# SwiGLU in three VectorE operations per half, and the transposes of the activations at other places among the grains

## The chip, the cores and the metric

The kernel runs on one core of a Trainium2 chip. The metric is the device time of one execution in microseconds (us). Before the change the median of three runs is 2194.89 us (2194.12 to 2195.54).

## What is computed

One layer of a hybrid decoder (a recurrent head group and a pooling group) for 1024 prompt tokens and 32 sample tokens, then a mixture of experts: the top 4 of 32 experts for each token. The change lies almost wholly in the experts. Cut to what matters (D_FF = D_MODEL = 1024, SWIGLU_LIMIT = 7, SWIGLU_ALPHA = 1.702):

```python
def moe(h, w_router, b_router, w_gu, b_gu, w_down, b_down):
    ...
    xs = hf[tok_sorted]
    gu = lax.ragged_dot(xs, w_gu, group_sizes) + b_gu[e_sorted]
    gate = jnp.minimum(gu[:, :D_FF], SWIGLU_LIMIT)
    up = jnp.clip(gu[:, D_FF:], -SWIGLU_LIMIT, SWIGLU_LIMIT)
    act = gate * jax.nn.sigmoid(SWIGLU_ALPHA * gate) * (up + 1.0)
    out = lax.ragged_dot(act.astype(w_down.dtype), w_down, group_sizes) + b_down[e_sorted]
    out = out * probs.reshape(-1)[order][:, None].astype(out.dtype)
```

## The kernel before

**Two stages.** mixing() does everything up to the router and lasts until about 654 us of the profiled execution. experts() follows. It goes over a table of items, and each item is 128 token rows of one expert, some with a tail of 32 or 64 further rows of the same expert. The table is made at run time. In the profiled execution there are 33 items: 17 without a tail, 12 with a tail of 32 rows and 4 with one of 64. Each item loads its expert's weights, 12 chunks of 1 MB (raw), on SP's queue.

**Precision.** Each matrix is split into two parts: ScalarE copies a grain of the weights into hi (split_hi, L2371), and VectorE subtracts it from raw into lo (split_lo, L2459). The rows and the activations are split in the same way (xs by L2375 and L2463, aT by L2383 and L2506). TensorE makes three products for one: hi by hi, hi by lo, lo by hi. hi and lo are rings of RING = 8 grains.

**An item on TensorE.** 16 up grains (up_grain, L2235 to L2238) and 8 down grains (down_grain, L2170 to L2174) of six matmuls of 128x512 each. ORDER gives the up grains: the first eight alternate between half 0 and half 1 of the 1024 columns, the next four belong to half 0, the last four to half 1. So half 0 of gate and up is complete after the 12th up grain and half 1 after the 16th. They accumulate in PSUM banks pg[u][b] (u: gate or up, b: half). bias() starts these banks (L2228, which is therefore the first TensorE instruction of each item). SwiGLU then makes act1 ("actm" in the trace) from a half, transpose_act turns it on TensorE into bank pt[0] (L2165), and ScalarE and VectorE split it into aT. transpose_rows does the same for the rows of the next item (L2159, bank pt[1]). After the up grains the order is: transposes of half 0, those of the tail, those of the next rows' first half, down grains 0 and 1, transposes of half 1, down grain 2, transposes of the rows' second half, down grains 3 to 7.

**SwiGLU.** swiglu(i, b) is four VectorE operations of 128x512: clamp gate (L2473), clamp up (L2474), gate times the routing weight times the sigmoid (L2477), times (up + 1) (L2483). The sigmoid is ScalarE's (squash, L2379) and reads the clamped gate. swiglu_tail does the same for a tail (L2493 to L2501, sigmoid L2397).

**What sets the order.** Every engine runs its own list in order. Semaphores tie them: "lo" (a split grain is there), "used" (TensorE is done with a grain, so its place in the ring is free), "act", "aT", "alo" for the activations. On VectorE the list of an item is: the splits up to the third down grain, SwiGLU of the tail, SwiGLU of half 0, two splits, the low part of aT, SwiGLU of half 1, the low part of the next rows, two splits, the low part of aT, of the rows, one split, then the first eight grains of the next item. ScalarE's list has the same shape; after the first six grains of the next item it copies the output y out of PSUM (L2422, L2424), and in items with a tail the tail's output before them (y_t, L2416). GpSimd gathers the rows and adds y to the sum in HBM by indirect DMA.

**Bias.** mixing() loads b_gu (L1052), GpSimd splits it into three bf16 parts (L1785, L1789) and stores them in HBM (L1793); experts() loads them in one DMA (L2000).

## Time and profile before

| | us |
|---|---|
| median of three runs | 2194.89 |
| span of the profiled execution | 2192.6 |
| start-up and mixing() | 0 to about 654 |
| expert items | 665.9 to about 2140 |
| after the last item | about 2140 to 2192.6 |

| items of the profiled execution (numbered from 0) | length, us |
|---|---|
| without tail, behind one without (14, 15, 16, 21, 25, 28, 29, 30) and item 2 | 36.8 |
| item 0 | 42.25 |
| without tail, behind one with a tail (9, 20, 27; 13) | 37.8; 37.5 |
| the same where a new group of six starts (6, 18, 24) | 38.9 |
| tail of 32 rows (3, 4, 5, 7, 8, 11, 17, 19, 22, 23, 26) | 49.1 |
| item 1 (tail of 32) | 53.75 |
| tail of 64 rows (10, 12, 31, 32) | 59.6 to 59.9 |

The length of an item is the distance between the first L2228 of two items. Busy times are shares of the span. In a timeline a row gives start, length, engine, line, operation, tiles and count; in brackets stands the idle time of the engine ahead of it and what ended that.

### The profile page before, as it was taken

The numbers are of one execution on the slowest core, as the hardware profiler recorded it, in microseconds if no ns is written. First come the engines' busy times: TensorE is split into PE (matmuls) and PEld (weight loads), VectorE is DVE, ScalarE is ACT, GpSimd is POOL, SyncE is SP. The second block draws the span as 40 slices with busy tenths as digits, with TensorE's granted clock in tenths as the row PEclk, the third lists the DMA queues.
The fourth block names the chain that finished last, engine by engine and source line by source line (L and its number), as shares of the span: only waits on it lengthen the run. The fifth ranks groups of instructions, "written<-read, shape, count | busy, mean of one in ns | idle before, by whom it ended". The sixth has DMA issues, their size and how long they took to land.

```text
span 2192.6 us, 38702 instructions
## 1 busy us (share of the span) xinstructions
PE 2059.1 (94%) x11946; PEld 1503.0 (69%) x11947; DVE 1621.2 (74%) x2213; ACT 1279.9 (58%) x1717; POOL 784.6 (36%) x997
## 2 busy tenths in 40 slices
PE   6998999999958999999999999999999999999995
PEld 4996766666647676676666677767676676777552
DVE  4533456666668687787777689988897798899667
ACT  3632443334316676676765568767776676877544
POOL 3224345555623233223331323433232233334124
PEclk7999999999969999999999999999999999999997
DMA  9767511211268787898887789999898898999665
GB/s 343 232 222 267 170 49 51 68 49 54 87 229 330 264 316 281 293 351 289 278 310 255 260 294 375 364 341 331 290 370 324 287 339 333 345 359 390 243 226 180
DMA packets 154530, 572.25 MB, mean 261 GB/s; under 512 B 22560, under 2 KB 41773, under 8 KB 120165
## 3 DMA queue, kind: packets, MB, share of 16 engines
q1 hardware_dynamic: 127405, 511.87, 62.1%
q0 software_dynamic: 25520, 56.53, 10.6%
q10 hardware_dynamic: 1552, 3.13, 0.4%
q8 instruction: 34, 0.56, 0.1%
q14 instruction: 19, 0.16, 0.0%
HBM read 521.36 MB, written 50.29 MB: 261 GB/s over the span
## 4 chain that ended last, share of the span: by engine, by line
PE 53%; DVE 6%; issue 6%; ACT 4%; DVEq 1%; DMA 0%; ACTq 0%; POOLq 0%
PE pg L2235 9%; PE pg L2236 9%; PE pg L2238 9%; PE py L2194 6%; PE py L2170 4%; PE py L2171 4%; PE py L2174 4%; PE pg L2208 3%; DVE lo L2459 3%; ACT hi L2371 2%; PE pt L2165 1%; PE pg L2228 1%; DVE pair L2477 1%; DVE pair L2473 1%; ACT sigm L2379 1%
## 5 line engine op out<-in xcount | busy, mean ns | idle before, releaser
L2235 PE MATMUL pg<-hi,xs 128*128 128x512 f32 x1056 | 429.4, 407 | 0.0
L2236 PE MATMUL pg<-lo,xs 128*128 128x512 f32 x1056 | 411.8, 390 | 0.0
L2459 DVE TENSOR_TENSOR lo<-spare,hi 128x1024 fp32r<-128x1024 f32 x264 | 306.3, 1221 | 85.2 <-ACT hi L2371 82.2
L2459 DVE TENSOR_TENSOR lo<-w_out,hi 128x1024 fp32r<-128x1024 f32 x272 | 312.4, 1220 | 59.2 <-ACT hi L2371 59.1
L2238 PE MATMUL pg<-hi,xs 128*128 128x512 f32 x1056 | 325.5, 389 | 0.0
L2459 DVE TENSOR_TENSOR lo<-raw,hi 128x1024 fp32r<-128x1024 f32 x264 | 314.1, 1220 | 7.1
L2371 ACT ACTIVATE hi<-spare 128x1024 fp32r<-128x1024 f32 x264 | 260.2, 1050 | 43.7 <-PE pg L2238 43.7
L2371 ACT ACTIVATE hi<-raw 128x1024 fp32r<-128x1024 f32 x264 | 271.0, 1053 | 25.1 <-PE pg L2238 24.2
L2371 ACT ACTIVATE hi<-w_out 128x1024 fp32r<-128x1024 f32 x272 | 265.5, 1050 | 32.4 <-SPq L2002 28.0
L2235 PEld LDWEIGHTS pg<-hi,xs 128*128 128x128 f32 x1056 | 198.3, 188 | 72.7 <-DVE lo L2459 13.3
L2170 PE MATMUL py<-hi,aT 128*128 128x512 f32 x528 | 218.8, 414 | 12.1 <-ACT aT L2383 5.5
L2238 PEld LDWEIGHTS pg<-hi,xs 128*128 128x128 f32 x1056 | 198.2, 188 | 42.1
L2236 PEld LDWEIGHTS pg<-lo,xs 128*128 128x128 f32 x1056 | 198.5, 188 | 39.2
L2171 PE MATMUL py<-lo,aT 128*128 128x512 f32 x528 | 207.9, 394 | 0.0
L2132 POOL DMA_INDIRECT moe_rows<-actm,now x33 | 99.8, 3023 | 266.5 <-ACT actm L2424 266.5
L2174 PE MATMUL py<-hi,aT 128*128 128x512 f32 x528 | 175.7, 394 | 1.8 <-DVE aT L2506 1.8
L2127 POOL DMA_INDIRECT moe_rows<-pair,now_u x16 | 23.6, 1475 | 324.1 <-ACT pair L2416 324.1
L2170 PEld LDWEIGHTS py<-hi,aT 128*128 128x128 f32 x528 | 99.9, 189 | 50.3 <-DVE lo L2459 18.1
L657 PE MATMUL X<-w_out,mixT 128*128 128x512 f32 x256 | 121.6, 601 | 2.0 <-issue 2.0
L2174 PEld LDWEIGHTS py<-hi,aT 128*128 128x128 f32 x528 | 99.4, 189 | 26.5 <-DVE aT L2506 4.8
L2379 ACT ACTIVATE sigm<-pair 128x512 f32<-128x512 f32 x66 | 41.8, 633 | 123.7 <-DVE pair L2473 123.7
L2171 PEld LDWEIGHTS py<-lo,aT 128*128 128x128 f32 x528 | 100.2, 190 | 17.1
(487 smaller groups left out, 3646.2 us busy)
## 6 DMA issues: line engine op xcount, KB each, us to landing
w_out<-in_w_gu SPq DMA_DIRECT2D x136, 1024.0 KB, 6.9
spare<-in_w_gu SPq DMA_DIRECT2D x132, 1024.0 KB, 10.3
raw<-in_w_down SPq DMA_DIRECT2D x132, 1024.0 KB
ada_w<-in_w_ada SPq DMA_DIRECT2D x4, 2048.0 KB
spare<-in_w_ada SPq DMA_DIRECT2D x4, 2048.0 KB
moe_rows<-small SPq DMA_DIRECT2D x9, 512.0 KB, 6.7
w_v<-in_w_in SPq DMA_DIRECT2D x2, 2048.0 KB, 17.4
w_i<-in_w_in SPq DMA_DIRECT2D x2, 2048.0 KB, 18.6
```

Source lines behind the costliest of these rows:

```text
L657: last = pe.matmul(bank[:, :], mixT[:, kt * P:(kt + 1) * P], w_out[:, kt, n * 512:(n + 1) * 512], start=(kt == 0), stop=(kt == KT - 1))
L2132: pool.indirect_dma_start(scratch["acc"][:, :], bass.IndirectOffsetOnAxis(ap=now[:, 1:2], axis=0), y[:, :], None, compute_op=ALU.add).then ...
L2170: pe.matmul(py[n][:, :], aT[:, kt, 0, :], hi[q % RING][:, n, :], start=(kt == 0), stop=False)
L2171: pe.matmul(py[n][:, :], aT[:, kt, 0, :], lo[q % RING][:, n, :], start=False, stop=False)
L2174: return pe.matmul(py[n][:, :], aT[:, kt, 1, :], hi[(GU + kt) % RING][:, n, :], start=False, stop=(kt == KT - 1))
L2194: last = pe.matmul(py[u][g * T:(g + 1) * T, :], xs_t[:, kt * T:(kt + 1) * T], raw[kt][:, part(T, u), g * W:(g + 1) * W], start=False, stop ...
L2208: last = pe.matmul(pg[1][0][n * T:(n + 1) * T, 0:W], aT_t(T)[:, c, g * T:(g + 1) * T], raw[KT + kt // 2][:, kt % 2, n * W:(n + 1) * W], st ...
L2235: pe.matmul(pg[u][b][:, :], xs[:, kt, 0, :], wh[:, u, :], start=False, stop=False)
L2236: pe.matmul(pg[u][b][:, :], xs[:, kt, 0, :], wl[:, u, :], start=False, stop=False)
L2238: last = pe.matmul(pg[u][b][:, :], xs[:, kt, 1, :], wh[:, u, :], start=False, stop=(kt == KT - 1))
L2371: act.activation(hi[q % RING][:, :, :], grain(q % GRAINS), ACT.Copy).then_inc(s["hi"], 1)
L2459: dve.tensor_tensor(lo[q % RING][:, :, :], grain(q % GRAINS), hi[q % RING][:, :, :].bitcast(F32), ALU.subtract).then_inc(s["lo"], 1)
```

## The change

SwiGLU becomes three VectorE operations per half. The bias of up is raised by 1 when the bias is split, so that clamping up between -6 and 8 gives up + 1 at once (first operation). ScalarE's sigmoid reads the unclamped gate from PSUM, as soon as the grains are used. The second operation reads the gate from PSUM too, takes the minimum with 7 and multiplies by the sigmoid; the third takes the minimum with GLU_LIMIT = 7 sigmoid(11.914) and multiplies by up + 1. The routing weight moves to the copies of y and y_t on ScalarE, as a scale for each partition. bias() waits for "glu" in place of "up".

TensorE transposes half 0 (and the tail) ahead of the last up grain; those of half 1 stand behind three down grains in place of two, and those of the rows' second half behind down grain 3 in place of ahead of it. ScalarE and VectorE take the last down grain's split ahead of these rows.

The bias is held in another order of rows, so that its upper half is a run of partitions: four DMAs load it, one GpSimd operation adds 1, and three DMAs read it back in experts().

```diff
@@ -15,6 +15,7 @@
+import math
 from contextlib import ExitStack
...
@@ -51,6 +52,7 @@
 ALPHA = 1.702
+GLU_LIMIT = LIMIT / (1.0 + math.exp(-ALPHA * LIMIT))
 EPS = 1e-6
...
@@ -728,7 +730,7 @@
             last.then_inc(s["cT_ps"], 1)
-            pe.wait_ge(s["small_in"], 48)
+            pe.wait_ge(s["small_in"], 32)
             pe.transpose(T0[:, 0:3 * H], small[0:3 * H, :], ident[0:3 * H, 0:3 * H]).then_inc(s["cols_ps"], 1)
...
@@ -1049,7 +1051,8 @@
             act.dma_start(small[2 * H:3 * H, :], a["pool_scale"].rearrange("o (h p) -> (o h) p", p=P)).then_inc(s["small_in"], 16)
-            act.dma_start(bias_f, a["b_gu"][0].rearrange("e (c n) -> (e c) n", n=HW)).then_inc(s["small_in"], 16)
+            for c in range(2 * FF // HW):
+                act.dma_start(bias_f[c * E:(c + 1) * E, :], a["b_gu"][0][:, c * HW:(c + 1) * HW]).then_inc(s["bias_in"], 16)
             act.dma_start(n1[:, :], a["norm1"].broadcast_to([P, D])).then_inc(s["rows_in"], 16)
...
@@ -1779,8 +1782,10 @@
             pool.wait_ge(s["cnt"], 1)
-            pool.wait_ge(s["small_in"], 48)
-            done = 9
+            pool.wait_ge(s["bias_in"], 64)
+            pool.tensor_scalar(bias_f[2 * E:, :], bias_f[2 * E:, :], 1.0, 1.0, ALU.mult, ALU.add).then_inc(s["c0"], 1)
+            done = 10
+            pool.wait_ge(s["c0"], done)
             for j, part in enumerate(bias_parts):
...
@@ -1790,7 +1795,7 @@
             for j, part in enumerate(bias_parts):
-                pool.dma_start(scratch["bias"][j * E:(j + 1) * E, :].rearrange("e (c n) -> (e c) n", n=HW), part).then_inc(s["list_out"], 16)
+                pool.dma_start(scratch["bias"][j], part).then_inc(s["list_out"], 16)
             pool.memset(reset[:, :], 1.0).then_inc(s["c0"], 1)
...
@@ -1997,7 +2002,8 @@
             sp.dma_start(table[:, :], scratch["table"].rearrange("i c -> (i c)").unsqueeze(0)).then_inc(s["table"], 16)
-            sp.dma_start(bgu[0:PARTS * E, :], scratch["bias"]).then_inc(s["b_in"], 16)
+            for j in range(PARTS):
+                sp.dma_start(bgu[j * E:(j + 1) * E, :].rearrange("e (c n) -> e c n", n=HW), scratch["bias"][j].rearrange("(c e) n -> e c n", e=E)).then_inc(s["b_in"], 16)
             for c in range(KT):
...
@@ -2223,7 +2229,7 @@
                     pe.wait_ge(s["y_t"], i + 1)
-                pe.wait_ge(s["up"], i * 2 + 1 + b)
+                pe.wait_ge(s["glu"], i * 2 + 1 + b)
                 for u in range(2):
...
@@ -2274,24 +2280,24 @@
                             last.then_inc(s["gt_mm"], 1)
+                    if q == GU - 1:
+                        transpose_act(i, 0)
+                        if tail:
+                            tail_act(i, tail)
                     up_grain(i, q)
...
-                transpose_act(i, 0)
-                if tail:
-                    tail_act(i, tail)
                 transpose_rows(i + 1, 0)
...
                 for kt in range(FOOT):
-                    if kt == 2:
-                        transpose_act(i, 1)
-                    if kt == 3:
-                        transpose_rows(i + 1, 1)
                     if tail and kt == 0:
...
                         down_tail(i, 0, tail)
+                    if kt == 3:
+                        transpose_act(i, 1)
                     down_grain(i, kt)
+                transpose_rows(i + 1, 1)
                 pe.wait_ge(s["aT"], i * 2 + 2)
...
@@ -2316,7 +2322,7 @@
             run_in(10)
-            pe.wait_ge(s["b_in"], 16)
+            pe.wait_ge(s["b_in"], 16 * PARTS)
             pe.wait_ge(s["table"], 16)
...
@@ -2375,8 +2381,11 @@
             def squash(i, b):
-                act.wait_ge(s["gate"], i * 2 + b + 1)
-                act.activation(sig[:, :], gate[:, :], ACT.Sigmoid, scale=ALPHA).then_inc(s["sig"], 1)
+                wait_used(act, i, (GU - 4 if b == 0 else GU) - 1)
+                act.wait_ge(s["glu"], i * 2 + b + 2)
+                if b == 0:
+                    act.wait_ge(s["glu_t"], i + 1)
+                act.activation(sig[:, :], pg[0][b][:, :], ACT.Sigmoid, scale=ALPHA).then_inc(s["sig"], 1)
...
@@ -2393,8 +2402,9 @@
                 if tail:
-                    act.wait_ge(s["gate_t"], i + 1)
-                    act.activation(sig[:, 0:per_group(tail)], gate[:, 0:per_group(tail)], ACT.Sigmoid, scale=ALPHA).then_inc(s["sig_t"], 1)
+                    act.wait_ge(s["gt_mm"], i + 1)
+                    act.wait_ge(s["glu"], i * 2 + 2)
+                    act.activation(sig[:, 0:per_group(tail)], py[0][:, 0:per_group(tail)], ACT.Sigmoid, scale=ALPHA).then_inc(s["sig_t"], 1)
                 squash(i, 0)
...
@@ -2407,21 +2417,24 @@
                 act_cols(i, 1)
+                split_hi(i, GU + 7)
                 rows_hi(i + 1, 1)
-                split_hi(i, GU + 7)
                 if tail:
...
                     T, W = tail, per_group(tail)
+                    weight = now_t if T == TAILS[0] else now_u
+                    act.wait_ge(s["now"], i + 1)
                     for n in range(P // T):
-                        last = act.activation(pair[0:T, n * W:(n + 1) * W], pg[1][0][n * T:(n + 1) * T, 0:W], ACT.Copy)
+                        last = act.activation(pair[0:T, n * W:(n + 1) * W], pg[1][0][n * T:(n + 1) * T, 0:W], ACT.Copy,
+                                              scale=weight[n * T:(n + 1) * T, 2:3].bitcast(F32))
                     last.then_inc(s["y_t"], 1)
...
                 act.wait_ge(s["y_mm0"], i + 1)
-                act.wait_ge(s["y_out"], i * 32 + 32)
-                act.activation(y[:, 0:512], py[0][:, :], ACT.Copy).then_inc(s["y0"], 1)
+                act.wait_ge(s["now"], i + 1)
+                act.activation(y[:, 0:512], py[0][:, :], ACT.Copy, scale=now[:, 2:3].bitcast(F32)).then_inc(s["y0"], 1)
                 act.wait_ge(s["y_mm1"], i + 1)
-                act.activation(y[:, 512:1024], py[1][:, :], ACT.Copy).then_inc(s["y1"], 1)
+                act.activation(y[:, 512:1024], py[1][:, :], ACT.Copy, scale=now[:, 2:3].bitcast(F32)).then_inc(s["y1"], 1)
                 for q in range(RING - 2, RING):
...
@@ -2470,36 +2483,31 @@
                     dve.wait_ge(s["y_out"], i * 32 + 32)
-                dve.tensor_scalar(gate[:, :], pg[0][b][:, :], LIMIT, None, ALU.min).then_inc(s["gate"], 1)
-                dve.tensor_scalar(up[:, :], pg[1][b][:, :], -LIMIT, LIMIT, ALU.max, ALU.min).then_inc(s["up"], 1)
+                dve.tensor_scalar(up[:, :], pg[1][b][:, :], 1.0 - LIMIT, 1.0 + LIMIT, ALU.max, ALU.min).then_inc(s["up"], 1)
                 dve.wait_ge(s["sig"], i * 2 + b + 1)
-                dve.wait_ge(s["now"], i + 1)
-                dve.scalar_tensor_tensor(out=gate[:, :], in0=gate[:, :], scalar=now[:, 2:3].bitcast(F32), in1=sig[:, :],
-                                         op0=ALU.mult, op1=ALU.mult).then_inc(s["glu"], 1)
-                dve.wait_ge(s["glu"], i * 2 + b + 1)
-                dve.wait_ge(s["up"], i * 2 + b + 3)
+                dve.scalar_tensor_tensor(out=gate[:, :], in0=pg[0][b][:, :], scalar=LIMIT, in1=sig[:, :],
+                                         op0=ALU.min, op1=ALU.mult).then_inc(s["glu"], 1)
+                dve.wait_ge(s["glu"], i * 2 + b + 3)
+                dve.wait_ge(s["up"], i * 2 + b + 1)
                 if b:
                     dve.wait_ge(s["aTt_ps"], i + 1)
-                dve.scalar_tensor_tensor(out=act1[:, b * 512:(b + 1) * 512], in0=up[:, :], scalar=1.0, in1=gate[:, :],
-                                         op0=ALU.add, op1=ALU.mult).then_inc(s["act"], 1)
+                dve.scalar_tensor_tensor(out=act1[:, b * 512:(b + 1) * 512], in0=gate[:, :], scalar=GLU_LIMIT, in1=up[:, :],
+                                         op0=ALU.min, op1=ALU.mult).then_inc(s["act"], 1)
...
                 up_ps = py[0][:, W:2 * W] if T == TAILS[0] else py[1][:, :]
-                weight = (now_t if T == TAILS[0] else now_u)[:, 2:3].bitcast(F32)
                 dve.wait_ge(s["gt_mm"], i + 1)
                 dve.wait_ge(s["y_out"], i * 32 + 32)
-                dve.tensor_scalar(gate[:, 0:W], gate_ps, LIMIT, None, ALU.min).then_inc(s["gate_t"], 1)
-                dve.tensor_scalar(up[:, 0:W], up_ps, -LIMIT, LIMIT, ALU.max, ALU.min).then_inc(s["up_t"], 1)
                 dve.wait_ge(s["sig_t"], i + 1)
-                dve.wait_ge(s["now"], i + 1)
-                dve.scalar_tensor_tensor(out=gate[:, 0:W], in0=gate[:, 0:W], scalar=weight, in1=sig[:, 0:W],
-                                         op0=ALU.mult, op1=ALU.mult).then_inc(s["glu_t"], 1)
+                dve.tensor_scalar(up[:, 0:W], up_ps, 1.0 - LIMIT, 1.0 + LIMIT, ALU.max, ALU.min).then_inc(s["up_t"], 1)
+                dve.scalar_tensor_tensor(out=gate[:, 0:W], in0=gate_ps, scalar=LIMIT, in1=sig[:, 0:W],
+                                         op0=ALU.min, op1=ALU.mult).then_inc(s["glu_t"], 1)
                 dve.wait_ge(s["glu_t"], i + 1)
                 dve.wait_ge(s["up_t"], i + 1)
-                dve.scalar_tensor_tensor(out=act_t[:, 0:W], in0=up[:, 0:W], scalar=1.0, in1=gate[:, 0:W],
-                                         op0=ALU.add, op1=ALU.mult).then_inc(s["act_t"], 1)
+                dve.scalar_tensor_tensor(out=act_t[:, 0:W], in0=gate[:, 0:W], scalar=GLU_LIMIT, in1=up[:, 0:W],
+                                         op0=ALU.min, op1=ALU.mult).then_inc(s["act_t"], 1)
...
@@ -2519,7 +2527,7 @@
                 else:
-                    for name in ("gate_t", "up_t", "glu_t", "act_t"):
+                    for name in ("up_t", "glu_t", "act_t"):
                         dve.sem_inc(s[name], 1)
...
@@ -2532,15 +2540,15 @@
                 act_lo(i, 1)
+                split_lo(i, GU + 7)
                 rows_lo(i + 1, 1)
                 select(i + 1)
-                split_lo(i, GU + 7)
                 for q in range(RING):
...
             dve.sem_inc(s["y1"], 1)
-            dve.sem_inc(s["up"], 2)
+            dve.sem_inc(s["glu"], 2)
             for j in range(PARTS):
...
@@ -2631,7 +2639,7 @@
         "hTs": dram("h_sample", (P, KT * NS)),
-        "bias": dram("bias_parts", (PARTS * E, 2 * FF), BF16),
+        "bias": dram("bias_parts", (PARTS, 2 * FF // HW * E, HW), BF16),
     }
```

## Rows read from the trace of the kernel before

**Rows 1.** The page, busy time of an engine: us, share of the span, instructions.

```profile
PE 2059.1 (94%) x11946; PEld 1503.0 (69%) x11947; DVE 1621.2 (74%) x2213; ACT 1279.9 (58%) x1717; POOL 784.6 (36%) x997
```

**Rows 2.** Stretches: window, length, then busy us of PE, PEld, DVE, ACT, POOL; clock, DMA.

```profile
1400.00:2140.00 740.00, 722.39 (x3726) 528.22 (x3725) 619.64 (x658) 516.09 (x624) 240.72 (x279) 1.00 0.89 322
```

**Rows 3.** Timeline of PE in item 16, without a tail.

```profile
1400.84 0.61 PE L2228 MATMUL pg<-bgu,sel 128*128 128x512 bf16 x2
...
1422.15 0.39 PE L2235 MATMUL pg<-hi,xs 128*128 128x512 f32 x1
...
1423.52 0.60 PE L2165 MATMUL pt<-ident,actm 128*128 128x128 f32 x4
1423.95 0.60 PE L2159 MATMUL pt<-ident,xg 128*128 128x128 f32 x4
1424.88 0.49 PE L2170 MATMUL py<-hi,aT 128*128 128x512 f32 x1 [0.33 <-ACT aT L2383]
...
1426.36 0.40 PE L2170 MATMUL py<-hi,aT 128*128 128x512 f32 x1
...
1428.47 0.66 PE L2165 MATMUL pt<-ident,actm 128*128 128x128 f32 x4 [0.57 <-DVE actm L2483]
...
1437.62 0.61 PE L2228 MATMUL pg<-bgu,sel 128*128 128x512 bf16 x2
```

**Rows 4.** Timeline of DVE in item 16, SwiGLU of half 0.

```profile
1419.36 0.68 DVE L2473 TENSOR_SCALAR pair<-pg 128x512 f32<-128x512 f32 x1
1419.96 0.68 DVE L2474 TENSOR_SCALAR pair<-pg 128x512 f32<-128x512 f32 x1
1420.74 0.75 DVE L2477 SCALAR_TENSOR_TENSOR pair<-pair,now,sigm 128x512 f32<-128x512 f32 x1
1421.63 0.69 DVE L2483 SCALAR_TENSOR_TENSOR actm<-pair 128x512 f32<-128x512 f32 x1
```

**Rows 5.** Timeline of ACT in item 16.

```profile
1420.07 0.63 ACT L2379 ACTIVATE sigm<-pair 128x512 f32<-128x512 f32 x1 [2.09 <-DVE pair L2473]
...
1432.43 5.79 ACT L2371 ACTIVATE hi<-w_out 128x1024 fp32r<-128x1024 f32 x6
```

**Rows 6.** Timelines of item 24, behind a tail item: one row of PE, two of DVE.

```profile
1747.48 0.61 PE L2228 MATMUL pg<-bgu,sel 128*128 128x512 bf16 x2
...
1755.88 9.18 DVE L2459 TENSOR_TENSOR lo<-spare,hi 128x1024 fp32r<-128x1024 f32 x8 [2.14 <-ACT hi L2371]
...
1768.38 0.68 DVE L2473 TENSOR_SCALAR pair<-pg 128x512 f32<-128x512 f32 x1
```

**Rows 7.** Timelines of item 11, tail of 32: two of PE, one of DVE, one of ACT.

```profile
1212.71 0.60 PE L2159 MATMUL pt<-ident,xg 128*128 128x128 f32 x4
1213.93 1.93 PE L2208 MATMUL pg<-raw,xs_t 128*32 128x256 f32 x32 [0.61 <-ACT xs_t L2404]
...
1207.35 0.69 DVE L2473 TENSOR_SCALAR pair<-pg 128x512 f32<-128x512 f32 x1
...
1224.39 1.55 ACT L2416 ACTIVATE pair<-pg 32x256 f32<-32x256 f32 x4 [1.73 <-PE pg L2208]
```

**Rows 8.** Groups by line, ScalarE: count, busy us, mean ns of one, idle before.

```profile
L880 ACT ACTIVATE rs<-ss,eps 128x1 f32<-128x1 f32 x16 | 4.7, 296 | 0.4
...
L2386 ACT ACTIVATE spark<-spark 1x1 f32<-1x1 f32 x33 | 6.7, 203 | 0.4
```

**Rows 9.** Timelines of PE and POOL at the start.

```profile
14.21 3.64 PE L510 MATMUL L<-ada_w,add 128*32 128x128 f32 x64 [5.99 <-DMA gate<-in_b_ada]
...
51.88 0.54 POOL L1698 DMA_DIRECT2D h_tiles<-hTf  x1 [28.78 <-ACT hTf L920]
```

**Rows 10.** DMA over items 13 to 16 (1290 to 1437), its issues, and SP's queue.

```profile
DMA packets 10900, 53.92 MB, mean 367 GB/s; under 512 B 1836, under 2 KB 1836, under 8 KB 6805
...
w_out<-in_w_gu SPq DMA_DIRECT2D x16, 1024.0 KB, 9.2
...
1411.61 7.13 SPq L2009 DMA_DIRECT2D w_out<-in_w_gu  x4
```

## The prediction

> **What bounds the kernel now.** I read the busy shares first, then the table of stretches, then the timelines of one item. TensorE (PE) is busy for 94% of the span [rows 1], and in the expert stage it is busier still: 722.39 of 740 us, at full clock, with VectorE at 84% and ScalarE at 70% of the same stretch [rows 2]. So the expert stage is TensorE's own work plus short holes, and only the holes can be won. Over 33 items there are three.
>
> In an item without a tail (17 of 33; I call them plain) the timeline of PE [rows 3] shows two. The four transposes of half 0 start at 1423.52 and those of the next item's rows at 1423.95, so four transposes take 0.43; the down grains could start at 1424.38 and start at 1424.88, behind the wait for aT: 0.50 lost. A grain behind such a break takes 1.48 (1424.88 to 1426.36) against 1.37 (1422.15 to 1423.52). Down grain 1 would end at 1427.72, and the transposes of half 1 start at 1428.47, behind actm: 0.75 lost.
>
> In an item with a tail (16 of 33) the third hole is in front of down_tail: row transposes at 1212.71, plus 0.43, is 1213.14, and L2208 starts at 1213.93: 0.79 lost, behind aT_t [rows 7].
>
> Seven of the plain items are worse: those that follow a tail item (6, 9, 13, 18, 20, 24, 27). There SwiGLU of half 0 starts late and TensorE waits for it; item 24 takes 38.9 by the table of items, against 36.78 (1400.84 to 1437.62 [rows 3]).
>
> **The change, part by part.** *Moved transposes, plain item.* Transposes of half 0 now stand before the last up grain (which starts at 1422.15, that is 21.31 behind the item's start at 1400.84). aT is then copied while that grain and the row transposes run, so the 0.50 goes. The transposes of half 1 get one more down grain (1.37) of cover and the shorter SwiGLU, so the 0.75 goes. One more break is made (half 0 alone, then the rows): 1.48 - 1.37 = 0.11. An item without waits is 36.78 - 0.50 - 0.75 + 0.11 = 35.64. What is late next: the copy of half 1 now has only down grain 3 (1.48) and the rows' transposes (0.43), against 0.6 for the copy; it fits.
>
> *Is half 0 ready at 21.31?* This is the step that decides. SwiGLU before: gate at 1419.36, third operation at 1420.74, last at 1421.63 with 0.69 [rows 4], 2.96 in all. After: `up` first, 0.60 later the product with the sigmoid (the spacing of the two PSUM reads, 1419.36 to 1419.96), which no longer waits for ScalarE, whose sigmoid (0.63 [rows 5]) starts on its own when the 12th grain is used, some 1.5 us before VectorE gets there; then 0.89 to the last (as 1420.74 to 1421.63) and 0.69: 2.18, and 0.05 until the transposes, 2.23. That is 0.78 less per half on VectorE.
>
> The price of the product's new operand in PSUM: the clamps from PSUM take 0.68 and the last operation, from SBUF, 0.69 [rows 4], so I take 0.69. The Trainium skill (VectorE: DVE Perf Modes, section on the TRN2 errata) counts 120 fixed cycles for an operand in PSUM and 58 for SBUF at 0.96 GHz, which would be 0.065 more; by it the sum below would lose 17 x 0.065 = 1.1 us. The two rows show no such difference.
>
> But VectorE may get there later than now. The splits of the next item start on ScalarE at 1432.43, 5.19 before the next item's start [rows 3, 5], behind rows_hi of the second half and one more hi. After the change the row transposes come behind down grain 3 and hi of the last grain is taken before them, so the first hi of the next item starts some 4.70 before that start: 0.49 later. The y copies behind six of these now carry a per-partition scale. A pointer operand shows in ScalarE's small operations: 296 ns with a pointer (L880), 203 without (L2386) [rows 8]; I take 0.09 for each, bounds 0 and 0.15. Two copies: 0.19. All of it reaches SwiGLU, since VectorE runs in one chain behind these hi. So gate at 18.52 becomes 18.52 + 0.68 = 19.20, and half 0 is ready at 19.20 + 2.23 = 21.43, against 21.31: 0.1 lost. Ten plain items of this kind save 36.78 - 35.64 - 0.1 = 1.04 each: **10.4**.
>
> *Plain items behind a tail.* Here the hi of the next item start behind the y_t copies (four at 32 wide, L2416, 1.55 [rows 7]), whose place against the item's end does not move; each gets the scale: 4 x 0.09 + 0.19 = 0.56 later (two at 64 wide: 0.38). VectorE starts half 0 in item 24 at 20.90 (1768.38 - 1747.48 [rows 6]); after, 21.46 + 2.23 = 23.69, so the moved transposes wait 2.38: 35.64 + 2.38 = 38.02, 0.90 less than now. In items 9, 20 and 27 the same chain starts 1.1 earlier and they take 37.8, with the same saving; item 13 starts at 19.45 and saves 1.1. Sum 6 x 0.90 + 1.1 = **6.5**. The shorter SwiGLU hardly helps these: they lose at the first transposes what they win behind them.
>
> *Tail items.* VectorE starts half 0 at 1207.35 [rows 7], 26.59 behind the start, only 0.1 earlier than that after the change, since the tail's sigmoid now comes ahead of its up clamp and takes the place of the operation saved. It ends 2.23 later at 28.8, and the last up grain starts at 29.9: 1.1 of cover. aT_t is then long there, so 0.79 goes and 0.11 for the break comes: 0.68 x 16 = **10.9**. At 64 wide the cover is about 0.3.
>
> *The rest.* Start: ScalarE issues three more DMAs, about 0.37 each, ahead of the first sigmoid; TensorE then waits 5.99 for in_b_ada [rows 9], which hides 1.1. GpSimd gets one more operation (0.6 to 1.2 by its neighbours' lengths) and idles 28.78 behind it [rows 9]: nothing. If that cover were gone it would be 2 us. The bias load becomes three DMAs of 1 KB rows ahead of L2228 at 665.9, eleven us after issue: nothing, at most 1. Last item: scaled copies, 0.2. bias() now waits for glu in place of up, done 10 us before: nothing. ScalarE's squash now waits for used and blocks rows_hi(0) and two hi behind it, until the last up grain ends; before it waited 1.4 longer, for gate. The wait of the y copies for `now` replaces one for y_out and is met 25 us earlier. Items 0 and 1 each take some 5 us more than their like (table of items), with holes whose cause the trace doesn't give; I leave them as they are, give or take 3.
>
> Sum: 10.4 + 6.5 + 10.9 - 0.2 = 27.6. The profiled span 2192.6 becomes 2165.0; the median 2194.89 lies 2.3 above that span, so I forecast **2167**. A bound for what is unknown: with free pointers and no lateness at 21.31 it is 27.6 + 1.0 + 3.9 = 32.5 (2162), with the start-up holes also shorter 2158; with 0.15 for a pointer 6 us less is won in the worst case, 2171.
>
> **The rivals.** *Tail items gain nothing*: down_tail waits for something else at the same time, the y copies' semaphores or the weights. For it: L2208 stands behind several waits. Against: the trace names aT_t in all of them, and y0, y1 were set 30 us earlier. 2194.9 - 16.7 = 2178. Chance 0.08.
>
> *The DMA becomes the bound of runs of plain items.* Over items 13 to 16 the queues are full: 53.92 MB at 367 GB/s [rows 10]. The new pace wants 3% more. If it can't be had, plain items behind plain ones stay at 36.8 and the time is 2167 + 10 = 2177. Against: w_out is issued at 1411.61, lands about 9.2 later and is first split at 1432.43 [rows 5, 10], 11 us in hand; a run has at most four plain items, which would use up 4 us. Chance 0.05.
>
> *The other side: slower, by the moved transposes.* TensorE works in order, so what half 0 is late at 21.31 it pays in full, where before it had the last up grain (1.37) as cover. Let half 0 be L later than worked out, because the sigmoid and the product both read PSUM while TensorE writes it, and slow each other. Plain items pay L, tail items L - 1.1: 27.6 is gone at L = 1.5, and L = 2 gives 2194.9 - 27.6 + 34 + 14 = 2215. For it: ScalarE has never read the gate from PSUM beside VectorE's read in this trace. Against: `gate` and `up` take 0.68 from PSUM while TensorE is busy [rows 4]; each of two operations would have to double. Chance 0.05; half of that lateness, L of 1 to 1.5, lands within 0.2%, which is also about what a measurement of this kernel can tell from no change: 0.05.
>
> *More than I count* (lateness of plain items behind tails disappears, because VectorE's chain is shorter by 1.6 per item): another 7 x 1.8 = 13, 2154. Against: VectorE's chain restarts behind ScalarE's hi, not behind its own backlog (idle 2.14 in item 24 [rows 6]). Chance 0.07.
>
> **Numbers.** Forecast (2158 to 2172): 0.70. Tails gain nothing 0.08, DMA 0.05, more 0.07, no change 0.05, slower 0.05. The range 2157 to 2179 takes in the forecast, both cases near 2178 and the start-up holes, and leaves out 0.17. Faster by over 0.2%: 0.90; within: 0.05; slower: 0.05.
>
> **What would show it.** Right: plain items behind plain ones take 35.6 to 35.8; tail items 48.4 against 49.1; no idle at L2170 and L2208; the transposes of half 0 wait about 1 to 2.5 in the seven plain items behind tails and next to nothing elsewhere; those of half 1 never wait. VectorE saves about 1.6 per plain item and PE stays at full clock. Wrong: transposes of half 0 that wait over 1.2 in every plain item, a new wait of L2170 for the second aT, or hi waiting for raw.

## The result, and the profile after

The changed kernel takes 2165.9 us (median, 2164.7 to 2167.6), the kernel before, measured beside it, 2195.1: a ratio of 0.9865 (0.9851 to 0.9879). It is 1.35% faster; 2167 was forecast. The profiled span is 2164.8 against 2192.6, so 27.8 us are to be found in the two traces; 27.6 had been summed up.

The page of the changed kernel, busy times; then two stretches of it (window, length, busy us of PE, PEld, DVE, ACT, POOL, then clock, DMA share, GB/s):

```profile
PE 2046.6 (95%) x11913; PEld 1500.8 (69%) x11947; DVE 1566.4 (72%) x2131; ACT 1285.9 (59%) x1717; POOL 737.2 (34%) x998
```

```profile
1400.00:2140.00 740.00, 722.69 (x3747) 528.21 (x3763) 600.04 (x628) 520.83 (x632) 224.00 (x284) 0.99 0.89 324
...
1283.00:1425.00 142.00, 141.29 (x651) 115.03 (x654) 135.51 (x141) 116.91 (x137) 45.65 (x64) 1.00 1.01 375
```

VectorE lost 55 us of work and ScalarE gained 6 (the scales) [rows 1]. The second stretch is the four plain items 13 to 16: PE is busy 141.29 of 142 us.

Lines moved: bias is L2234, up grains L2241 to L2244, transposes of the activations L2171, of the rows L2165, down grains L2176 to L2180, down_tail L2214, the clamp of up L2486, the product L2488, the last operation L2494.

The timeline of PE in item 16, the same places as in [rows 3]:

```profile
1390.08 0.38 PE L2234 MATMUL pg<-bgu,sel 128*128 128x512 bf16 x1
...
1411.17 0.60 PE L2171 MATMUL pt<-ident,actm 128*128 128x128 f32 x4
1411.53 0.48 PE L2241 MATMUL pg<-hi,xs 128*128 128x512 f32 x1
...
1412.99 0.60 PE L2165 MATMUL pt<-ident,xg 128*128 128x128 f32 x4
1413.35 0.48 PE L2176 MATMUL py<-hi,aT 128*128 128x512 f32 x1
...
1417.57 0.60 PE L2171 MATMUL pt<-ident,actm 128*128 128x128 f32 x4
...
1425.55 0.38 PE L2234 MATMUL pg<-bgu,sel 128*128 128x512 bf16 x1
```

No row carries a bracket: nothing waits in this item, which takes 35.47 (1390.08 to 1425.55) in place of 36.78. A point to read with care: the first of the two bias matmuls has no record here (0.38, x1, against 0.61, x2 in [rows 3]), so in this trace every item seems to start 0.23 late. Lengths are not touched; times within an item are counted below from 1389.85.

VectorE and ScalarE in the same item, as in [rows 4, 5]:

```profile
1408.88 0.68 DVE L2486 TENSOR_SCALAR pair<-pg 128x512 f32<-128x512 f32 x1
1409.48 0.68 DVE L2488 SCALAR_TENSOR_TENSOR pair<-pg,sigm 128x512 f32<-128x512 f32 x1
1410.19 0.69 DVE L2494 SCALAR_TENSOR_TENSOR actm<-pair 128x512 f32<-128x512 f32 x1
```

```profile
1407.44 0.60 ACT L2388 ACTIVATE sigm<-pg 128x512 f32<-128x512 f32 x1 [0.45 <-PE pg L2244]
...
1420.52 3.89 ACT L2377 ACTIVATE hi<-w_out 128x1024 fp32r<-128x1024 f32 x4
```

SwiGLU starts 19.03 behind the start of the item and is through at 21.03, 0.29 before its transposes start (21.32). The sigmoid is ready 0.8 before VectorE starts the clamp of up.

Where VectorE comes late, the moved transposes wait. Item 24 (compare [rows 6]), PE and then VectorE:

```profile
1729.07 0.38 PE L2234 MATMUL pg<-bgu,sel 128*128 128x512 bf16 x1
...
1752.36 0.66 PE L2171 MATMUL pt<-ident,actm 128*128 128x128 f32 x4 [2.03 <-DVE actm L2494]
...
1766.77 0.38 PE L2234 MATMUL pg<-bgu,sel 128*128 128x512 bf16 x1
```

```profile
1737.77 9.17 DVE L2472 TENSOR_TENSOR lo<-spare,hi 128x1024 fp32r<-128x1024 f32 x8 [2.00 <-ACT hi L2377]
...
1750.27 0.68 DVE L2486 TENSOR_SCALAR pair<-pg 128x512 f32<-128x512 f32 x1
```

All holes of PE in the two kernels come together in the groups by line (busy us, mean ns, then idle time ahead and what ended it). Before:

```profile
L2170 PE MATMUL py<-hi,aT 128*128 128x512 f32 x528 | 218.8, 414 | 12.1 <-ACT aT L2383 5.5 <-DVE lo L2459 3.6 <-issue 2.9
...
L2208 PE MATMUL pg<-raw,xs_t 128*32 128x256 f32 (+1 forms) x896 | 75.6, 412 | 9.8 <-ACT xs_t L2404 9.8
...
L2165 PE MATMUL pt<-ident,actm 128*128 128x128 f32 x264 | 40.9, 277 | 14.8 <-DVE actm L2483 14.8
```

After:

```profile
L2176 PE MATMUL py<-hi,aT 128*128 128x512 f32 x528 | 217.5, 412 | 9.7 <-issue 5.1 <-DVE lo L2472 4.6
...
L2171 PE MATMUL pt<-ident,actm 128*128 128x128 f32 x264 | 40.2, 275 | 9.7 <-DVE actm L2494 9.7
```

The waits for aT (5.5) and of down_tail (9.8) are gone. Those for act1 fell only from 14.8 to 9.7, all of it now in seven items. And the last parts of the first row, one hole in item 0 and one in item 1, grew from 6.5 to 9.7.

Sums of item lengths of the profiled executions, for the kernels of this study but e5 (17 plain and 16 tail items). The last item has no next one to end it and is counted to the start of its y copy on ScalarE. In the column after, the missing record puts item 0's start 0.2 late and takes 0.2 off the last item; the sum is not touched:

| us | before | after | e1 | e2 | e3 | e4 | e6 | e7 |
|---|---|---|---|---|---|---|---|---|
| start of item 0 | 665.9 | 665.4 | 665.1 | 669.9 | 664.9 | 665.6 | 666.7 | 664.2 |
| item 0 | 42.3 | 42.4 | 39.9 | 42.4 | 44.4 | 42.4 | 42.6 | 42.8 |
| item 1 | 53.8 | 54.7 | 54.4 | 56.5 | 55.5 | 54.7 | 54.2 | 54.7 |
| 9 plain (2, 14, 15, 16, 21, 25, 28, 29, 30) | 331.2 | 319.2 | 324.2 | 324.2 | 330.0 | 319.1 | 318.1 | 319.3 |
| item 6 | 38.9 | 39.3 | 37.4 | 39.7 | 41.7 | 36.3 | 35.9 | 37.1 |
| items 18, 24 | 77.8 | 75.4 | 74.9 | 76.1 | 81.1 | 72.6 | 71.6 | 74.3 |
| items 9, 20, 27 | 113.4 | 110.2 | 109.4 | 111.0 | 119.4 | 106.4 | 106.0 | 108.1 |
| item 13 | 37.5 | 36.2 | 36.0 | 36.6 | 39.2 | 35.5 | 35.3 | 35.7 |
| 11 tails of 32 | 540.0 | 532.5 | 540.5 | 532.5 | 533.2 | 532.5 | 532.3 | 532.5 |
| 4 tails of 64 | 241.1 | 238.5 | 241.6 | 241.2 | 242.9 | 236.8 | 236.8 | 238.4 |

### The profile page after: what moved, and what is told of

Its sections match the earlier page's. It is cut to its first block, busy times and chain, and to the rows that moved or that the text cites. A ratio compares the mean times of both kernels' runs of the same rounds, so it can differ in the third digit from the quotient of the medians.

```text
span 2164.8 us, 38691 instructions
## 1 busy us (share of the span) xinstructions
PE 2046.6 (95%) x11913; PEld 1500.8 (69%) x11947; DVE 1566.4 (72%) x2131; ACT 1285.9 (59%) x1717; POOL 737.2 (34%) x998
## 3 DMA queue, kind: packets, MB, share of 16 engines
q0 software_dynamic: 25520, 56.53, 10.4%
## 4 chain that ended last, share of the span: by engine, by line
PE 59%; issue 4%; DVE 3%; ACT 3%; DVEq 0%; ACTq 0%; DMA 0%; POOLq 0%
PE pg L2241 10%; PE pg L2242 9%; PE pg L2244 9%; PE py L2200 6%; PE py L2176 6%; PE py L2177 5%; PE py L2180 5%; PE pg L2214 3%; ACT hi L2377 2%; DVE lo L2472 2%; PE pt L2171 1%; PE pt L2165 1%; PE pg L2234 1%; PE pt L2186 0%; ACT L2395 0%
## 5 line engine op out<-in xcount | busy, mean ns | idle before, releaser
L2241 PE MATMUL pg<-hi,xs 128*128 128x512 f32 x1056 | 433.1, 410 | 0.0
L2244 PE MATMUL pg<-hi,xs 128*128 128x512 f32 x1056 | 326.1, 390 | 0.0
L2241 PEld LDWEIGHTS pg<-hi,xs 128*128 128x128 f32 x1056 | 198.6, 188 | 71.7 <-issue 14.1
L2244 PEld LDWEIGHTS pg<-hi,xs 128*128 128x128 f32 x1056 | 198.5, 188 | 42.6
L2176 PE MATMUL py<-hi,aT 128*128 128x512 f32 x528 | 217.5, 412 | 9.7 <-issue 5.1
L2180 PE MATMUL py<-hi,aT 128*128 128x512 f32 x528 | 174.6, 392 | 0.0
L2138 POOL DMA_INDIRECT moe_rows<-actm,now x33 | 55.6, 1686 | 265.2 <-ACT actm L2437 265.2
L2392 ACT ACTIVATE aT<-pt 128x512 fp32r<-128x512 f32 x66 | 39.5, 599 | 177.2 <-PE pt L2171 177.2
L2176 PEld LDWEIGHTS py<-hi,aT 128*128 128x128 f32 x528 | 100.2, 190 | 44.3 <-issue 18.0
L2180 PEld LDWEIGHTS py<-hi,aT 128*128 128x128 f32 x528 | 99.7, 189 | 22.3
## 6 DMA issues: line engine op xcount, KB each, us to landing
spare<-in_w_gu SPq DMA_DIRECT2D x132, 1024.0 KB, 10.2
```

What stands on the lines that cost most here:

```text
L2138: pool.indirect_dma_start(scratch["acc"][:, :], bass.IndirectOffsetOnAxis(ap=now[:, 1:2], axis=0), y[:, :], None, compute_op=ALU.add).then ...
L2176: pe.matmul(py[n][:, :], aT[:, kt, 0, :], hi[q % RING][:, n, :], start=(kt == 0), stop=False)
L2180: return pe.matmul(py[n][:, :], aT[:, kt, 1, :], hi[(GU + kt) % RING][:, n, :], start=False, stop=(kt == KT - 1))
L2241: pe.matmul(pg[u][b][:, :], xs[:, kt, 0, :], wh[:, u, :], start=False, stop=False)
L2244: last = pe.matmul(pg[u][b][:, :], xs[:, kt, 1, :], wh[:, u, :], start=False, stop=(kt == KT - 1))
```

## The experiments

All times are medians. The kernel before took 2193.6 beside e1 to e4 and 2195.3 beside e5 to e7.

**Each part alone.** e1 is the changed kernel with TensorE's order, and that of the last down grain's splits, put back:

```diff
-                    if q == GU - 1:
-                        transpose_act(i, 0)
-                        if tail:
-                            tail_act(i, tail)
                     up_grain(i, q)
+                transpose_act(i, 0)
+                if tail:
+                    tail_act(i, tail)
...
+                    if kt == 2:
+                        transpose_act(i, 1)
```

> The changed kernel with the transposes, and the order of the last split and the rows, as they were before; SwiGLU, bias and scales stay changed. Theory (each part closes its own hole): the shorter SwiGLU takes away the hole of 0.75 ahead of the transposes of half 1 in all 17 plain items and the late half 0 in the seven plain items behind tails (ready at 22.3, the old place of the transposes is 22.7; with a new group at 23.3, so 0.6 is left there), but neither the 0.50 behind the row transposes nor the 0.79 ahead of down_tail. Plain behind plain 36.0, behind a tail 36.0 and 36.7, tail items 49.1 as before. 10 x 0.75 + 3 x 1.75 + 3 x 2.25 + 1.5 = 21 us won, 2174. Rival (the moved transposes are what wins, the shorter SwiGLU only makes them possible): under 5 us won, over 2190.

Measured: 2175.4, ratio 0.9919 (0.9903 to 0.9936). e2 is the reverse, the new order with SwiGLU, bias and scales of before:

```diff
+                dve.tensor_scalar(gate[:, :], pg[0][b][:, :], LIMIT, None, ALU.min).then_inc(s["gate"], 1)
+                dve.tensor_scalar(up[:, :], pg[1][b][:, :], -LIMIT, LIMIT, ALU.max, ALU.min).then_inc(s["up"], 1)
...
-                act.activation(y[:, 0:512], py[0][:, :], ACT.Copy, scale=now[:, 2:3].bitcast(F32)).then_inc(s["y0"], 1)
+                act.activation(y[:, 0:512], py[0][:, :], ACT.Copy).then_inc(s["y0"], 1)
```

> The kernel before with only the moved transposes (and the last split ahead of the rows). Theory: half 0 of the long SwiGLU is ready at 21.6 in plain items behind plain ones, 0.3 behind the new place at 21.3, so these take 35.8; plain items behind a tail wait 1.5, with a new group 2.6; tail items of 32 take 48.4, those of 64 gain nothing (half 0 ready 0.6 behind the new place). 10 x 1.0 + 7 x 0.8 + 12 x 0.68 = 24 us won, 2171, up to 5 more if the clock falls in the three long waits. Rival (the moved transposes need the shorter SwiGLU): plain items wait more than the last up grain had covered, within 5 us of before.

Measured: 2178.9, ratio 0.9931 (0.9914 to 0.9947). The waits for act1, of e1 and then of e2:

```profile
L2171 PE MATMUL pt<-ident,actm 128*128 128x128 f32 x264 | 39.8, 273 | 1.9 <-DVE actm L2494 1.9
```

```profile
L2165 PE MATMUL pt<-ident,actm 128*128 128x128 f32 x264 | 40.8, 277 | 17.4 <-DVE actm L2483 17.4
```

With the short SwiGLU alone the waits for act1 are nearly gone and those for aT_t stay (tail items 540.5, as before). With the order alone the tails gain the same 7.5 as in the changed kernel, and the waits for act1 rise above those of before (14.8), because the moved transposes meet a SwiGLU that ends at 21.84 instead of 21.03: 0.4 in every plain item, where I had expected 0.3. The tails of 64 gain only with both parts (241.6 and 241.2 alone, 238.5 together). e2 came out 8 above its expectation: 2.0 by the nine plain items (324.2 for 9 x 35.8), 1.6 by halved clock (item 6 takes 39.7, items 18 and 24 take 38.1), 3.6 by larger holes in items 0 and 1; most of the rest lies in the same two items, where the halved clock lasts 6.8 us in item 1 and not 3.4. (Its profiled execution is 4 us longer than the median, with a stage that begins 4 late, for which I have no cause.) So each part earns in its own kind of item, tails of 32 by the order and plain items by both, and the short SwiGLU is what makes the order affordable. A detail of the table goes against the order: the seven plain items behind tails take 257.7 in e1 and 261.1 in the changed kernel. There the moved transposes lose 3.3 us, of which 1.6 is clock (below).

**The other side.** e3 makes half 0 late by two more operations, 1.45 together, of the same kind as the clamp:

```diff
+                if b == 0:
+                    for j in range(2):
+                        dve.tensor_scalar(up[:, :], pg[1][b][:, :], 1.0 - LIMIT, 1.0 + LIMIT, ALU.max, ALU.min).then_inc(s["pad"], 1)
+                        dve.wait_ge(s["pad"], i * 2 + j + 1)
                 dve.tensor_scalar(up[:, :], pg[1][b][:, :], 1.0 - LIMIT, 1.0 + LIMIT, ALU.max, ALU.min).then_inc(s["up"], 1)
```

> The changed kernel with two more clamps of up ahead of SwiGLU of half 0 on VectorE, which write what the third writes again: half 0 is some 1.4 us later. This puts the price on the rival that was to make the change slower. Theory (TensorE works in order and pays all that is beyond the cover): cover 0.45 in plain items behind plain ones, none behind tails, 1.7 in tail items of 32 and 0.7 at 64. 10 x 1.0 + 7 x 1.4 + 4 x 0.7 = 23 us slower than the changed kernel, 2189, and more where the clock falls in a wait. Rival (VectorE has slack and catches up, or the last up grain covers it): under 6 us, 2172.

Measured: 2203.7, ratio 1.0045 (1.0028 to 1.0062), 38 above the changed kernel. The transposes as a group, then two stretches: a plain item behind a plain one, and 8 us around the wait of item 9:

```profile
L2171 PE MATMUL pt<-ident,actm 128*128 128x128 f32 x264 | 43.2, 288 | 32.4 <-DVE actm L2498 32.4
```

```profile
1404.00:1444.00 40.00, 38.90 (x180) 31.19 (x179) 38.47 (x40) 32.47 (x38) 12.96 (x16) 1.00 1.00 381
...
1106.00:1114.00 8.00, 5.49 (x22) 4.27 (x21) 7.74 (x12) 2.59 (x4) 4.14 (x10) 0.79 0.99 398
```

The waits rose by 22.7 (9.7 to 32.4), which is what was expected of them: plain items behind plain ones take 1.3 more, tails of 32 nothing. The other 15 are mostly the clock. A wait of 1.1 leaves it at full speed (1.00, first stretch); behind each of the seven waits of 1.96 to 3.46 it fell from 2.4 to 1.2 GHz for 3.4 us, once for 6.8 (second stretch). The seven items lost 20.3, of which 10.1 are waits; 1.0 is the longer fall in item 6, and the other 9.2 over the six that had kept their clock in the changed kernel are 1.5 each, nearly half of 3.4. So 1.45 us of lateness in front of the last grain give up the whole gain and 10 us more. The rival had the gain just gone at 1.5; its own formula, 17 L + 16 (L - 1.1), has it gone at 1.37 and costs 30.3 at 1.45, where 37.8 were measured.

**The lateness behind tails.** The prediction said that in these seven items SwiGLU is late because the hi of the next item start behind the y_t copies. e4 takes two of the splits ahead of them:

```diff
                 rows_hi(i + 1, 1)
+                for q in range(2):
+                    split_hi(i, GRAINS + q)
                 if tail:
...
-                for q in range(RING - 2):
+                for q in range(2, RING - 2):
                     split_hi(i, GRAINS + q)
```

> The changed kernel, but in items with a tail ScalarE splits two grains of the next item before it copies the tail's output out of PSUM, in the time in which it waited for it. Theory (plain items behind tails are late because ScalarE starts their grains behind that copy): half 0 starts at 18.8 in them as elsewhere, the seven waits of 9.7 us in all are gone and so is the halved clock in item 6 (1.6): 11 us less than the changed kernel, 2155; tail items stay at 48.4. Rival (they are late by the branches of the items with a tail, or by VectorE's own backlog): the waits stay, within 2 us of the changed kernel. Rival: the later copy holds up bias() of the next item, slower.

Measured: 2152.8, ratio 0.9816 (0.9800 to 0.9833), 13 below the changed kernel, or 11.5 if each is taken against the kernel before that was measured beside it (40.7 less and 29.2 less). ScalarE ahead of item 24, then PE in it, then the transposes as a group of lines:

```profile
1714.92 2.00 ACT L2377 ACTIVATE hi<-w_out 128x1024 fp32r<-128x1024 f32 x2
1716.82 1.89 ACT L2430 ACTIVATE pair<-pg,now_t 32x256 f32<-32x256 f32 x4
1718.73 3.91 ACT L2377 ACTIVATE hi<-w_out 128x1024 fp32r<-128x1024 f32 x4
```

```profile
1743.84 0.66 PE L2171 MATMUL pt<-ident,actm 128*128 128x128 f32 x4 [0.59 <-DVE actm L2496]
```

```profile
L2171 PE MATMUL pt<-ident,actm 128*128 128x128 f32 x264 | 39.7, 273 | 1.9 <-DVE actm L2496 1.9
```

The four items 9, 13, 20 and 27 are now plain ones (35.5) and the three at the start of a group of six wait 0.6. The halved clock of item 6 is gone with its wait. The seven save 10.2 and the last item 1.9 (1.7 in the table); TensorE is as long in that item as before, but the y copy on ScalarE, which the chain behind the items hangs on, starts earlier. So the cause named is right. The profiled execution of e4 is 13.3 shorter, though, and the missing part is luck with the clock: behind the items four matmuls take 1.96 in e4 and 3.75 in the changed kernel. The matmuls and the clock around them, first of the changed kernel, then of e4:

```profile
2126.86 3.75 PE L2347 MATMUL pg<-spare,ident 128*128 128x512 f32 x4 [5.09 <-DVE hi L2579]
...
2126.00:2131.00 5.00, 4.14 (x6) 2.04 (x7) 2.93 (x3) 0.48 (x1) 5.00 (x2) 0.53 0.93 362
```

```profile
2115.21 1.96 PE L2347 MATMUL pg<-spare,ident 128*128 128x512 f32 x4 [1.01 <-DVE hi L2581]
...
2115.00:2120.00 5.00, 4.57 (x12) 2.23 (x13) 3.54 (x4) 0.50 (x1) 5.00 (x3) 1.00 1.01 405
```

In the profiled execution of e6, which has the same splits ahead, the clock there is halved again.

Why items at a group's start begin half 0 a further 1.0 later than the others behind tails stays open; I made no run for it.

**The price of the scales.** e7 copies y and y_t without them, so its sum over the experts is unweighted:

```diff
-                act.activation(y[:, 0:512], py[0][:, :], ACT.Copy, scale=now[:, 2:3].bitcast(F32)).then_inc(s["y0"], 1)
+                act.activation(y[:, 0:512], py[0][:, :], ACT.Copy).then_inc(s["y0"], 1)
```

> The changed kernel without the routing weights: the copies of y and y_t have no scale (the sum over the experts is then unweighted, all else is done). This puts the price on the pointer operand. Theory (0.09 for each copy on ScalarE, passed on to half 0 where that is late): plain items behind a tail of 32 start half 0 at 19.7 in place of 20.25 and wait 0.5 in place of 1.05, with a new group 1.5 in place of 2.0; nothing elsewhere. 6 x 0.55 + 0.4 = 3.7 us less than the changed kernel, with the halved clock of item 6 gone 5.3, so 2161 to 2162. Rival (the scale is free for the path): within 1 us.

Measured: 2160.7, ratio 0.9837 (0.9820 to 0.9853), 5.2 below the changed kernel. Its waits for act1:

```profile
L2171 PE MATMUL pt<-ident,actm 128*128 128x128 f32 x264 | 40.0, 274 | 5.5 <-DVE actm L2493 5.5
```

They are 4.2 less, and item 6 keeps its clock (37.1 against 39.3). Plain items behind plain ones don't change (319.3): the scale costs only where there is no margin.

**Fewer breaks.** e6 is e4 with each transposition of rows directly behind one of activations:

```diff
                             tail_act(i, tail)
+                        transpose_rows(i + 1, 0)
                     up_grain(i, q)
-                transpose_rows(i + 1, 0)
...
                         transpose_act(i, 1)
+                        transpose_rows(i + 1, 1)
                     down_grain(i, kt)
-                transpose_rows(i + 1, 1)
```

> The kernel of the run before with two splits ahead of the tail's copy, and on TensorE the next rows' transposes joined to those of the activations: half 0, tail and the first rows in one group ahead of the last up grain, half 1 and the second rows in one group ahead of down grain 3. Theory (each separate group of transposes costs 0.11 in the grain behind it, and all their inputs are ready at the joined places): 2 x 0.11 less in each of 33 items, 7 us, 2146; plain items 35.25, tail items 48.2. Rival (the rows' low part, which VectorE makes only behind SwiGLU of half 1, now holds the second group up): plain items longer than 35.5.

Measured: 2151.9, ratio 0.9790 (0.9774 to 0.9806). Against the kernel before that is 43.4 less, where e4 had 40.7: 2.7 more, of the 7 expected. PE in a plain item:

```profile
1406.13 0.60 PE L2171 MATMUL pt<-ident,actm 128*128 128x128 f32 x4
1406.56 0.60 PE L2165 MATMUL pt<-ident,xg 128*128 128x128 f32 x4
1406.92 0.48 PE L2241 MATMUL pg<-hi,xs 128*128 128x512 f32 x1
...
1408.38 0.39 PE L2176 MATMUL py<-hi,aT 128*128 128x512 f32 x1
```

I had counted 0.11 for a break. But four transposes that stand before a grain take 0.36 (1406.56 to 1406.92), and 0.43 only before other transposes (1406.13 to 1406.56). The grain behind a break pays 0.10 to 0.11 and the transposes before it give back 0.07, which leaves 0.03 to 0.04 for a break. Two fewer in a plain item bring 0.11 (35.35 against 35.46), 0.05 to 0.06 each, and tail items gain 0.02 of which I can't say why it is less. e6 is the fastest kernel of this study, though its interval overlaps that of e4.

**The holes of items 0 and 1.** e5 lets SP issue no weights for the items until TensorE is in item 0's last grains, so that no refill is on the queues at the hole:

```diff
+            sp.wait_ge(s["used"], 22)
             each_item(sp, item)
```

> The changed kernel, but SP loads no weights of item 1 until 22 grains of item 0 are used, so that the DMA queues are nearly empty when TensorE stands in item 0 behind down grain 4 (hole of 5.1, ends 35.0 behind the item's start). Read only that hole; the time as a whole gets worse, since item 1 waits for its weights. Theory (TensorE waits there for code that is fetched by DMA behind the weights: a packet of the instruction queue lies in that stretch): the hole shrinks to under 3. Rival (it is a fixed cost of the first pass, or a wait that has nothing to do with DMA): it stays near 5.

Measured: one run, 2181.1; its weights come late in item 1 (8.0 of waiting), so only the hole of item 0 counts. PE there, and the queues over 4 us (694 to 698 and 698 to 702), first of the changed kernel, then of e5:

```profile
694.74 0.60 PE L2165 MATMUL pt<-ident,xg 128*128 128x128 f32 x4
700.40 0.70 PE L2176 MATMUL py<-hi,aT 128*128 128x512 f32 x1 [5.06 <-issue]
```

```profile
q1 hardware_dynamic: 225, 1.61, 99.4%
...
q8 instruction: 1, 0.02, 1.6%
```

```profile
697.63 0.60 PE L2166 MATMUL pt<-ident,xg 128*128 128x128 f32 x4
700.90 0.79 PE L2177 MATMUL py<-hi,aT 128*128 128x512 f32 x1 [2.67 <-issue]
```

```profile
DMA packets 1, 0.02 MB, mean 4 GB/s; under 512 B 0, under 2 KB 0, under 8 KB 0
...
q8 instruction: 1, 0.02, 1.7%
```

In the changed kernel a packet of 16 KB on the instruction queue starts at 697.69, within the hole, and the next at 703.48; in e5 they start at 697.96 and 701.82, 3.86 apart in place of 5.79, and the hole is 2.67 in place of 5.06. In item 1 of e5, where the weights load again, the hole is 4.96. The traffic of the weights therefore makes up about half of the hole, as far as one run can show it.

What ends the hole stands in the traces of all nine kernels: in item 0 it ends 1.65 to 1.69 us behind the end of that packet, in item 1 1.51 to 1.57 behind the end of another, while the holes are 2.67 to 5.31 long. In the changed kernel the packet of item 0 takes 1.03 and is through at 698.72, and TensorE goes on at 700.40; in e5 it takes 1.28, is through at 699.24, and TensorE goes on at 700.90. No packet of this queue passes in items 2 to 31. So TensorE stands until this packet is there; that it holds code which TensorE runs for the first time is inferred, as the profile names no releaser. It fits the places (the first item without a tail and the first with one, ahead of the same down grain), but item 10, the first with a tail of 64, has neither packet nor hole (59.25, and 59.26 for item 12).

The size goes with the order: 5.0 to 5.3 in item 0 in all six kernels with the new order and the weights in flight (the changed one, e2, e3, e4, e6, e7), 3.6 in the two with the old (before and e1). With the old order the packet of item 0 starts 0.9 after TensorE has come to a stand, with the new one 2.3 to 2.6 after, and in e5 0.3 ahead of it. Before and after, the hole ends at nearly the same distance from the start of item 0, at 35.1 and 35.3, though TensorE gets there 1.3 earlier. That is no fixed end: in e1 TensorE comes 0.75 earlier than in the kernel before and goes on 0.77 earlier (34.36), and item 0 is 2.4 shorter, as its clock does not fall behind the hole. Why the packet comes later under the new order is open.

## Why the prediction was right, point by point

| term | predicted | measured |
|---|---|---|
| 10 plain items (9 and item 0) | 10.4 | 12.0 and -0.2 |
| 7 plain items behind tails | 6.5 | 6.5 (8.1 less 1.6 of clock) |
| 16 tail items (15 and item 1) | 10.9 | 10.1 and -1.0 |
| start and end | -0.2 | 0.4 |
| sum | 27.6 | 27.8 |

*Plain item without waits.* Predicted 35.64, measured 35.47. The term for the added break was too large (0.11 for 0.05), and the wait for aT too small by 0.07 (0.57 for 0.50, since the transposes ahead of it take 0.36 and not 0.43); about 0.05 more came from the transposes of half 1, which took 0.41 behind their wait and take 0.36 now.

*Is half 0 ready?* Predicted 21.43 against an arrival of 21.31, 0.1 lost; measured 21.03 against 21.32. Two terms were mis-sized. SwiGLU takes 2.01 and not 2.18, because the product and the last operation follow each other at 0.71, where I had carried over 0.89 from a pair whose first has a pointer operand. And it starts 0.51 later than before, not 0.68: the first hi of the next item came 0.39 later, not 0.49 (1420.52, 4.80 before the next item's start), and the chain behind it took 0.07 less than counted. So all nine keep 1.33 each, not 1.04.

*The operand in PSUM.* I took 0.69 for the product. The forms of VectorE after the change:

```profile
L2494 DVE SCALAR_TENSOR_TENSOR actm<-pair 128x512 f32<-128x512 f32 x66 | 45.7, 693 | 2.3
L2486 DVE TENSOR_SCALAR pair<-pg 128x512 f32<-128x512 f32 x66 | 45.3, 686 | 6.9 <-PE pg L2244 4.1
L2488 DVE SCALAR_TENSOR_TENSOR pair<-pg,sigm 128x512 f32<-128x512 f32 x66 | 45.1, 683 | 0.3
```

The product, which reads PSUM, takes 683 ns, the last operation, which reads SBUF alone, 693. The 65 ns more for a PSUM operand, an estimate from the fixed cycles that the Trainium skill gives (VectorE: DVE Perf Modes, section on the TRN2 errata), are not there.

*The scales.* I took 0.09 from two small operations [rows 8], one of them with a pointer. The forms of ScalarE after:

```profile
L2437 ACT ACTIVATE actm<-py,now 128x512 f32<-128x512 f32 x33 | 22.5, 681 | 1.3 <-PE py L2180 1.3
...
L2428 ACT ACTIVATE pair<-pg,now_t 32x256 f32<-32x256 f32 x48 | 22.4, 468 | 16.0 <-PE pg L2214 15.6
```

Before, the same groups of lines had 592 and 378 ns: 0.09 more in both sizes. By e7 the scales cost 5.5 of the stage, against 7 x 0.56 = 3.9 and the 1.6 of the clock in item 6.

*Behind tails.* Item 24: SwiGLU predicted at 21.46, measured 21.43; wait 2.38 predicted, 2.03 measured (the shorter SwiGLU); length 38.02 and 37.70. Right in mechanism (e4) and, by chance, in sum: 0.3 better in six items, and 1.6 given away in item 6, which I had not foreseen. Its transposes waited as long as those of items 18 and 24 (2.02, 2.04, 2.03), but behind them the clock fell:

```profile
966.00:970.00 4.00, 3.48 (x11) 2.80 (x12) 3.33 (x4) 0.60 (x1) 2.78 (x3) 0.59 1.01 420
1752.00:1756.00 4.00, 3.64 (x20) 3.12 (x21) 4.00 (x6) 2.08 (x4) 2.83 (x6) 1.00 1.01 422
```

The first row is item 6 (granted clock 0.59 on the mean of 4 us, 11 matmuls), the second item 24 (1.00, 20 matmuls). "PE stays at full clock" was wrong for this one item. (In items 0 and 1 the clock falls behind the holes, as in the kernel before.)

*Tails.* 0.68 for each of the 11 of 32 rows, exactly as summed (48.41 for 49.09); 0.64 at 64 rows. L2214 waits for nothing, so the rival that tails gain nothing is out. The cover of half 0 at 32 wide is 1.5 and not 1.1: in item 11 act1 is there at 28.22 and its transposes start at 29.73, and the lateness of 1.45 in e3 cost these items nothing (533.1 against 532.5).

*Left alone.* The holes of items 0 and 1 were taken as they are, give or take 3. They grew by 3.1, at the edge of that; this is the term I should have asked about. The prediction said that the trace doesn't give their cause; the trace of the kernel before has the packet of item 0 through at 699.35 and TensorE going on at 701.03, the same 1.68 later. The miss is hidden in the sum by the 0.29 that each of the nine plain items earned above its term (2.6) and by a stage that started 0.5 earlier. That 27.6 and 27.8 lie so close is luck: the mechanism of the three kinds of items is right, the sum is met because these errors cancel.

*DMA.* The queues gave 375 GB/s over items 13 to 16, against 367 [rows 10], and kept up at the new pace. The rival is out.

*The slower side.* It did not happen, as sigmoid and product read the gate without hindrance (0.60 and 0.68). e3 shows its price: of the 37.8 that 1.45 cost, 22.7 were waits, less than the 30.3 of the formula, since the covers were larger than counted; the rest, mostly the fall of the clock, had no term in it.

## What to carry to other kernels

Work moved ahead of the last stretch of a stage takes away the cover of whoever feeds it: compare arrival and readiness in every kind of item, not in the common one, and shorten the feeder first. Where a few items are late, look for what stands ahead of the feeder's own feeder; here two splits moved in ScalarE's list were worth 11.5 to 12 us, four tenths of the whole change. A hole left out of the sum as given can grow with the change, as here by 3.1 us; look in all queues for what is through shortly ahead of its end.

## What the runs showed of the hardware

- TensorE's clock fell from 2.4 to 1.2 GHz behind some waits of about 2 us and more: behind one of three of 2.0 in the changed kernel, two of three of 2.0 in e5, one of three of 2.4 in e2 and all seven of 1.96 to 3.46 in e3. It fell behind none of 1.5 and less, and not behind the hole of 3.59 in item 0 of e1. Such a fall lasted 3.4 us (6.8 in item 6 of e3) and cost 1.3 to 1.6 us on top of the wait. What tells the cases apart is open.
- In items 0 and 1 TensorE stands still for 2.7 to 5.3 us ahead of down grain 4 and goes on 1.5 to 1.7 us behind the end of a packet of 16 KB on the instruction queue, in all nine kernels; in item 0 for 5.06 while weights load and 2.67 without (one run).
- A break between transposes and grains costs TensorE 0.05 to 0.06 us, less than the 0.11 that the grain behind it shows.
